# Up projection of a ConvFFN: all own products of a half unit ahead of its halo products

**Profiler page.** How to read it: one execution, slowest core, us unless ns; L and a number is a source line. 1 busy time by engine, 2 the same in 40 slices (tenths; PEclk the granted TensorE clock), 3 DMA queues, 4 the chain that set the end, 5 groups by cost and what they waited for, 6 DMA issues and landing times.

```text
span 463.8 us, 5659 instructions; the slowest of 8 cores (454.5 to 463.8 us)
## 1 busy us (share of the span) xinstructions
PE 404.2 (87%) x2160; PEld 214.2 (46%) x2160; DVE 225.6 (49%) x572; ACT 146.2 (32%) x241; POOL 85.0 (18%) x110
## 2 busy tenths in 40 slices
PE   0546999899689978999896989999999599999994
PEld 0413758676566635776432354545344222332531
DVE  2599999995399966310232142222130404444721
ACT  4822054613440114452344233444120321110210
POOL 2582049935100002530320000000000000000000
PEclk9987999999989998999998899999999899999998
DMA  7999644959932458343499999998898469999700
GB/s 207 319 335 331 170 114 114 262 114 263 235 115 92 183 163 290 124 148 98 184 310 326 340 340 338 338 338 330 283 300 283 160 211 306 337 344 332 284 1 23
DMA packets 16714, 108.79 MB, mean 235 GB/s; under 512 B 2128, under 2 KB 2272, under 8 KB 4400
## 3 DMA queue, kind: packets, MB, share of 16 engines
q1 hardware_dynamic: 14560, 103.03, 67.6%
q0 software_dynamic: 1536, 4.48, 3.9%
q10 hardware_dynamic: 592, 0.94, 0.8%
HBM read 106.60 MB, written 1.57 MB: 233 GB/s over the span
## 4 chain that ended last, share of the span: by engine, by line
PE 60%; DMA 12%; POOL 4%; DVE 3%; issue 1%; ACT 1%; SPq 1%; ACTq 0%; DVEq 0%; POOLq 0%
PE bank L1438 57%; DMA h_hi<-panels 5%; DMA r_u<-u_dram 3%; DMA ring<-panels 2%; DMA u_dram<-r_u 2%; PE bank L1937 1%; POOL r_u L587 1%; POOL r_kv L569 1%; POOL r_kv L570 1%; PE bank L1538 1%; PE bank L1856 1%; SPq L504 1%; POOL r L574 1%; DVE ring_r L483 0%; POOL r L575 0%
## 5 line engine op out<-in xcount | busy, mean ns | idle before, releaser
L1438 PE MATMUL bank<-ring,r_s 128*128 128x512 f32 x96 | 45.5, 620 | 6.0 <-DMA ring<-panels 4.6
L1438 PE MATMUL bank<-h_hi_r,highs_r 128*128 128x512 f32 x80 | 33.6, 420 | 6.4 <-DVE h_lo_r L1092 5.2
L1438 PE MATMUL bank<-ring,r 128*64 128x512 f32 (+4 forms) x160 | 35.5, 559 | 0.0
L1399 DVE TENSOR_SCALAR r_s<-bank,cols_sb 128x64 f32<-128x64 f32 x44 | 12.1, 337 | 43.0 <-PE bank L1438 42.9
L1438 PEld LDWEIGHTS bank<-ring,r_s 128*128 128x128 f32 x96 | 18.0, 196 | 31.0 <-issue 23.0
L1438 PE MATMUL bank<-h_hi_r,ring_r 128*128 128x512 f32 x80 | 32.2, 403 | 0.0
L1438 PE MATMUL bank<-h_lo_r,highs_r 128*128 128x512 f32 x80 | 32.1, 401 | 0.0
L1438 PE MATMUL bank<-ring,cpad 128*32 128x512 f32 x168 | 22.6, 619 | 7.0 <-DMA ring<-panels 7.0
L1438 PE MATMUL bank<-highs_r,h_hi_r 128*128 128x512 f32 (+1 forms) x72 | 28.6, 398 | 0.0
L630 ACT ACTIVATE r<-bank 128x512 f32<-128x512 f32 (+1 forms) x28 | 15.6, 600 | 39.4 <-PE bank L1438 27.8
L1438 PE MATMUL bank<-highs_r,h_lo_r 128*128 128x512 f32 (+1 forms) x72 | 27.3, 379 | 0.0
(11 more groups left out here) (363 smaller groups left out, 753.4 us busy)
## 6 DMA issues: line engine op xcount, KB each, us to landing
ring<-panels SPq DMA_DIRECT2D x55, 1024.0 KB, 9.6
highs<-panels SPq DMA_DIRECT2D x10, 1024.0 KB, 13.7
h_hi<-panels SPq DMA_DIRECT2D x10, 1024.0 KB, 12.0
h_lo<-panels SPq DMA_DIRECT2D x10, 1024.0 KB, 11.3
r<-panels SPq DMA_DIRECT2D x8, 1024.0 KB, 10.9
r_kv<-panels SPq DMA_DIRECT2D x3, 1024.0 KB, 8.6
r<-x SPq DMA_DIRECT2D x4, 512.0 KB, 9.2
u_dram<-r_u POOLq DMA_DIRECT2D x1, 1024.0 KB, 9.1
```

The lines of the kernel that those rows point to most:

```text
L1399: ts(cb[:, t % 2, r], turned(t)[:, b, s, 2:2 + OWN], col("conv_w", 2 * 2 * NF + ch), col("conv_b", ch), ALU.mult, ALU.add).then_inc(conv_0, 1)
L1438: ins = pe.matmul(dst, w, moving, start=start, stop=stop, **kw)
```

**Timings so far.**

| what | before |
|---|---|
| median of 3 runs | 465.23 us (464.45 to 465.41) |
| the profiled execution, its own time | 465.87 us |
| its span, slowest core (7) | 463.8 us |
| spans of the 8 cores | 454.5 to 463.8 us |
| TensorE busy | 404.2 us (87%) |
| VectorE, ScalarE, GpSimd busy | 225.6, 146.2, 85.0 us |
| DMA | 108.79 MB, mean 235 GB/s |
| chain that ended last | PE 60%, DMA 12%, POOL 4%, DVE 3% |

**Computes.**

```python
def causal_dwconv(x, w, b):                      # CONV_W = 3
    T = x.shape[1]
    xp = jnp.pad(x, ((0, 0), (CONV_W - 1, 0), (0, 0)))
    return sum(w[j] * xp[:, j:j + T] for j in range(CONV_W)) + b

def conv_ffn(h, w_up, conv_w, conv_b, w_down):   # w_up: 1024 x 5632, w_down: 2816 x 1024
    u = causal_dwconv(h @ w_up, conv_w, conv_b)
    g, val = jnp.split(u, 2, axis=-1)
    return (jax.nn.gelu(g, approximate=True) * val) @ w_down
...
    h = rmsnorm(x, ffn_pre_g[l]) * (1.0 + scale) + shift
    y = conv_ffn(h, ffn_w_up[l], ffn_conv_w[l], ffn_conv_b[l], ffn_w_down[l])
    x = x + gate * rmsnorm(y, ffn_post_g[l])
```

**Change tried.** Before, a half unit goes through its four blocks two at a time: own products of blocks 0 and 1, halo products of blocks 0 and 1, own products of 2 and 3, halo products of 2 and 3. Now the own products of blocks 0 to 3 come first and the halo products of 0 to 3 follow. The products, their operands, banks and signals are the same, as is the order within each bank.

```diff
-                for kk in range(0, 4, 2):
-                    for k in (kk, kk + 1):
-                        if u == 0:
-                            if 4 * half + k in (3, 7):
-                                acc_copied(pe, ACC["h2T"] + half)
-                            else:
-                                pe.wait_ge((h2_first, h2_part)[half], k + 1)
-                        for s in range(2):
-                            mm(own_bank(u)[OWN * s:OWN * s + OWN, 0:width], h2[:, 4 * half + k, P - OWN:P], w[s][:, k],
-                               half == k == 0, half == 1 and k == 3, skip_group_check=True)
+                for k in range(4):
+                    if u == 0:
+                        if k == 3:
+                            acc_copied(pe, ACC["h2T"] + half)
+                        else:
+                            pe.wait_ge((h2_first, h2_part)[half], k + 1)
+                    for s in range(2):
+                        mm(own_bank(u)[OWN * s:OWN * s + OWN, 0:width], h2[:, 4 * half + k, P - OWN:P], w[s][:, k],
+                           half == k == 0, half == 1 and k == 3, skip_group_check=True)
+                for kk in (0, 2):
                     for s in range(2):
                         for k in (kk, kk + 1):
                             at = GW * (2 * s + k - kk)
```

**Forecast.** The prediction took TensorE to bound the up projection. Saving 0.29 us in each of 12 half units gave 3.5 us, less 0.1 for the first: 465.2 - 3.4 = 461.8 us, range 460.7 to 463.4.

**After the run.** Faster: a run takes 0.7% less time than it did.

| what | before | after |
|---|---|---|
| median | 465.19 us (8 runs) | 462.38 us (8 runs) |
| ratio after / before | | 0.993, 95% interval 0.9909 to 0.9951 |
| the profiled execution, its own time | 465.87 us | 463.10 us |
| its span, slowest core | 463.8 us (core 7) | 461.0 us (core 6) |

The kernel is 2.8 us faster; the interval of the ratio stands for 2.3 to 4.2 us. Three lines of the page of after, for the slowest core: the span, the busy times, and the chain of waits by engine.

What follows compares the result with a forecast made beforehand.

Steps and rivals of the forecast that it cites:

- What bounds the stage: Up projection: TensorE busy for all 6.40 us of a full half unit; DMA full but some 15 us ahead.
- 0.29 us in a half unit: Up projection: one own-halo round fewer per half unit, narrow ones too, saves 0.29 us in each of 12, 3.5 in all.
- The first half unit: Very first half unit: halo products no longer cover the wait for the last two blocks of h2; 0.1 us taken off.
- 3.4 forecast: Whole kernel: total gain of 3.4 us on the chain that sets the end, from 465.2 to 461.8 us.
- The strongest way to the other side: Up projection: DMA at its limit and halo weight loads unhidden at 0.1 us a pass return the gain, about 466.2 us.

**Why the prediction was right.**

**The main cause.** The kernel became 2.8 us faster (465.19 to 462.38 us, interval 2.3 to 4.2) because TensorE changes between products 64 columns wide and products 32 columns wide once inside each half unit of the up projection instead of three times, and each such change costs 0.14 to 0.15 us, where one pass (two of the wide products or four of the narrow ones side by side) takes 0.43 us. A kernel with two changes had 5.71 us for the products of a full half unit, and one with four had 6.00, between and beyond the 5.56 of after and the 5.85 of before. When the halo products were made 64 wide as well, still in a bank of their own, both orders had 7.14 us: without a change of shape the order is worth nothing. The change of bank is free: the step over it is 0.43 us like every other.

**What bounds the stage: right.** The prediction took TensorE as the only limit in the up projection, with the transfers ahead of their use. Each of the eleven half units behind the first gave its 0.29 us to the end of the kernel: from the first product of the second half unit to the end of the down projection it was 84.46 us on the slowest core before (373.01 to 457.47) and 81.28 after (373.39 to 454.67), 3.18 us less, where 11 x 0.29 is 3.19. On the other seven cores it was the same to 0.01 us.

**0.29 us in a half unit: right.** The prediction took the length of a round of four own passes and two halo passes (2.87 us), less six passes at 0.43, as what one round pays for its changes of shape, and left one round out of each half unit. Full half units with their turn step went from 6.39 to 6.10 us, narrow ones from 3.84 to 3.54. What the change itself was made of, of shape or of bank, the prediction did not ask; the kernels with 64-wide halo products answered it. That the narrow ones would give the same was also right: the cost is one of the border and not of the columns that are multiplied (512 and 256). The Trainium skill, TensorEngine Tiling (Array Packing), Key Properties, says that changing the tiling mode drains TensorE, while another tile of the same mode doesn't. The trace agrees: no weight load runs for 0.81 to 0.84 us at a change of shape and for 0.28 to 0.30 us elsewhere, also where only the bank and the place in the array change.

**The first half unit: the step that missed.** The prediction took off 0.1 us there, since halo products would no longer cover the wait for the later blocks of h2, the input of the up projection. No such wait came. On core 5 the weight loads of the own passes in the first half unit start each 0.43 us once the clock is up (367.08, 367.51, 367.94, 368.37, 368.80); on core 6, still at a granted clock of 0.50, they start each 0.85 to 0.86 us (366.82, 367.67, 368.53, 369.38). Neither has a step that stands out. Where the clock rose early, that half unit took 5.99 us from its first product to the first of the next (before: 6.31), so it gave its whole 0.3 us as well. The full term is then 12 x 0.29 = 3.5 us instead of 3.4. Whether a wait would show if the clock were at 1.00 from the first product isn't shown: on each of the eight cores, before and after, it stood at 0.50 for the first microsecond of that half unit.

**3.4 forecast, 2.8 measured.** A gain of 3.4 us lies inside the interval of 2.3 to 4.2 us, so the runs don't show a lost gain; nor do the whole times bear out 3.4 against 2.8. It is the stage that bears out the 0.29 us. How single executions scatter can be told from the two profiled ones: the slowest core of after began the transposes ahead of the up projection 0.70 us earlier (364.01 against 364.71), lost 1.08 us in the first half unit (7.48 us against 6.40), and gained 3.18 behind it: 0.70 - 1.08 + 3.18 = 2.80 us, the difference of the spans. The 1.08 us are a matter of the clock, of which the last section tells: against the quickest core of each kernel (5.99 and 6.31 us) a later rise of the clock cost the first half unit 1.49 us after and 0.09 before, and the new order gave 0.32 back. That the difference of the two spans comes to the 2.8 us of the medians is chance.

**The strongest way to the other side: it didn't come.** It had two parts, priced together at a return of the whole gain (466.2 us). Longer halo runs might leave their weight loads unhidden, at 0.1 us a pass, a price that no row had shown; but halo passes inside the run of four follow at 0.43 us like all others, and their loads start after a pause of 0.30 us, so the cost was nothing. And DMA might bind: TensorE now asks for two panels of 1.05 MB each 6.10 us, 344 GB/s, and DMA moved 353 GB/s in such a stretch. It did not bind, as TensorE is busy all through, but it lost some of its lead: its transfers end about 1 us earlier than before and TensorE reaches the down projection 2.8 us earlier, so that 1.8 us of a lead of some 15 are gone.

**What to carry to other kernels.**

Where products of two column widths alternate in a stage that TensorE bounds, count the borders between the widths: each cost 0.14 to 0.15 us here, whatever the length of the products, and sorting them by width cost nothing, since the two kinds add up in different banks and the order within each bank stayed. Changes of bank, of accumulation group and of weights within one width cost nothing here (0.43 us from pass to pass, as elsewhere). Look then at what the next faster stage would ask of DMA: at 6.10 us for a half unit the demand (344 GB/s) has come up to what the transfers moved in such a stretch (353 GB/s, at a DMA share of 1.01), and this gain has already taken 1.8 us of their lead. They can be faster, 381 GB/s in the narrow half unit of after, so how much more the lead would bear was not tried.

**What the runs showed of the hardware.**

**What a change of shape costs.** Between products of 128x64 and of 128x32 weights, FP32, each change costs 0.14 to 0.15 us on average, and TensorE loads no weights for 0.81 or 0.84 us around it, against 0.28 to 0.30 us between passes of one shape.

**When the clock comes back.** Ahead of the up projection TensorE waits 5.5 us for a normalisation, and its granted clock is then 0.50 (the lower level, 1.2 GHz) for the transposes and the first products. How soon it came back to 1.00 (2.4 GHz) differed from core to core of one execution. The first half unit in the timelines of before, core 7:

```profile
366.61 6.47 PE L1438 MATMUL bank<-h_hi,r 128*64 128x512 f32 x32
```

and of after, core 6 and core 5:

```profile
365.91 7.55 PE L1438 MATMUL bank<-h_hi,r 128*64 128x512 f32 x32
...
365.60 6.08 PE L1438 MATMUL bank<-h_hi,r 128*64 128x512 f32 x32
```

The same instructions took 7.55 and 6.08 us on two cores of one execution. One microsecond of each, as stretches of core 6 and of core 5 of after (the clock is the third number from the end):

```profile
368.00:369.00 1.00, 1.00 (x4) 0.24 (x2) 0.00 (x0) 0.00 (x0) 0.00 (x0) 0.50 0.00 0
...
368.00:369.00 1.00, 1.00 (x8) 0.36 (x6) 0.00 (x0) 0.00 (x0) 0.00 (x0) 1.00 0.00 0
```

Their transposes had begun within 0.31 us of each other (364.01 and 363.70), and yet one clock was up by 367 us and the other only just after 370. Over the eight cores this half unit took 6.31 to 7.80 us before and 5.99 to 7.51 after, with means of 6.80 and 6.87. So a cost of up to 1.5 us falls on some cores and not on others (on three of eight before, on five of eight after), and it is as large as half the effect under study; that is why the stage behind it, equal to 0.02 us on all cores, tells more than two whole times. What decides when the clock rises was not tried, nor whether the order of the products has a part in it.
